# Scan operands and semaphores of a stick-breaking attention step: second operand from SBUF instead of PSUM

**Profiler page.** The page is one execution under the profiler, slowest core; times in us unless marked ns, Lnnn a source line. Parts: engine busy times, 40 slices in busy tenths (PEclk is TensorE's granted clock), DMA queues, the critical chain, the costliest instruction groups (busy, mean ns, idle before and its releaser), DMA issues. The chain is left out here.

```text
span 2346.8 us, 30065 instructions
## 1 busy us (share of the span) xinstructions
PE 2312.3 (99%) x10928; PEld 1905.4 (81%) x10928; DVE 1444.3 (62%) x1682; ACT 1060.1 (45%) x1659; POOL 1198.6 (51%) x819
## 2 busy tenths in 40 slices
PE   8999999999999999999999999999999999999998
PEld 5888888888777888888788888888888777888887
DVE  6566652764497456458887787723854595366366
ACT  4555542443375254331466666632342573255220
POOL 1555543874366344535465565644763555445331
PEclk9999999999999999999999999999999999999999
DMA  5544422123213412364354544322134124312442
GB/s 202 192 156 154 128 106 94 54 81 126 94 59 108 140 54 63 112 251 159 102 161 135 162 153 130 113 90 77 54 118 137 44 62 130 126 54 77 143 171 81
DMA packets 99186, 273.19 MB, mean 116 GB/s; under 512 B 9312, under 2 KB 30944, under 8 KB 98016
## 3 DMA queue, kind: packets, MB, share of 16 engines
q1 hardware_dynamic: 97600, 266.56, 34.4%
q10 hardware_dynamic: 1440, 4.72, 0.6%
HBM read 208.33 MB, written 62.91 MB: 116 GB/s over the span
## 5 line engine op out<-in xcount | busy, mean ns | idle before, releaser
L2166 POOL TENSOR_TENSOR WLS<-SR,WHS 128x512 fp32r<-128x512 f32 x264 | 410.8, 1575 | 158.8 <-ACT WHS L1050 152.4
L724 PE MATMUL J<-XBH,WHS 128*128 128x512 f32 x1152 | 453.6, 394 | 2.6 <-ACT ST L1132 2.0
L726 PE MATMUL J<-XBH,WLS 128*128 128x512 f32 x1152 | 449.3, 390 | 0.0
L725 PE MATMUL J<-XBL,WHS 128*128 128x512 f32 x1152 | 448.9, 390 | 0.0
L724 PE MATMUL J<-XBH,WH 128*128 128x512 f32 x864 | 342.6, 396 | 2.6 <-DVE XBL L1582 1.7
L726 PE MATMUL J<-XBH,WL 128*128 128x512 f32 x864 | 337.0, 390 | 0.0
L725 PE MATMUL J<-XBL,WH 128*128 128x512 f32 x864 | 336.8, 390 | 0.0
L724 PEld LDWEIGHTS J<-XBH,WHS 128*128 128x128 f32 x1152 | 216.4, 188 | 49.6 <-ACT ST L1132 3.2
L726 PEld LDWEIGHTS J<-XBH,WLS 128*128 128x128 f32 x1152 | 216.2, 188 | 45.9
L725 PEld LDWEIGHTS J<-XBL,WHS 128*128 128x128 f32 x1152 | 216.5, 188 | 43.0
L2209 POOL TENSOR_TENSOR REST<-REST,SHARE 128x512 f32<-128x512 f32 (+3 forms) x160 | 168.0, 1051 | 157.0 <-DVE REST L1770 150.4
(11 more groups left out here) (331 smaller groups left out, 4815.3 us busy)
## 6 DMA issues: line engine op xcount, KB each, us to landing
RAW<-w SPq DMA_DIRECT2D x144, 512.0 KB, 3.8
pk_m<-MB SPq DMA_DIRECT2D x56, 512.0 KB, 5.1
MB<-pk_m SPq DMA_DIRECT2D x48, 512.0 KB, 3.9
KC<-pk_k SPq DMA_DIRECT2D x40, 512.0 KB, 5.3
VC<-pk_v SPq DMA_DIRECT2D x40, 512.0 KB, 4.5
BRAW<-w SPq DMA_DIRECT2D x64, 256.0 KB, 5.1
XRAW<-xt SPq DMA_DIRECT2D x8, 1024.0 KB, 13.0
pk_v<-STL SPq DMA_DIRECT2D x16, 512.0 KB, 5.1
```

The costliest lines, as they stand in the source:

```text
L724: nc.tensor.matmul(to, wh, xh, start=first, stop=True, skip_group_check=True)
L725: nc.tensor.matmul(to, wh, xl, start=False, stop=True, skip_group_check=True)
L726: return nc.tensor.matmul(to, wl, xh, start=False, stop=True, skip_group_check=True)
L2166: low = G_.tensor_tensor(WLS[:, k, :], SR[:, k, :], WHS[:, k, :].bitcast(F32), ALU.subtract)
```

**Timings so far.**

- time, median of 3: 2348.51 us (2347.98 to 2348.64)
- profiled execution: 2348.64 us, span 2346.8 us
- TensorE busy: 2312.3 us, 99%
- VectorE busy: 1444.3 us, 62%
- ScalarE busy: 1060.1 us, 45%
- GpSimd busy: 1198.6 us, 51%
- granted TensorE clock: 0.999

**Computes.**

```python
z = jnp.einsum('bhqd,bhnkd->bhqnk', q_blk, k_pre) * scale
log_1m = jnp.where(valid, jax.nn.log_sigmoid(-z), 0.0)
within = jnp.einsum('bhqnk,kj->bhqnj', log_1m, suffix)
totals = jnp.sum(log_1m, axis=-1)
later = lax.cumsum(totals, axis=3, reverse=True) - totals
w = jnp.where(valid, jnp.exp(jax.nn.log_sigmoid(z) + within + later[..., None]), 0.0)
o = jnp.einsum('bhqnk,bhnkd->bhqd', w.astype(v.dtype), v_pre)
```

**Patch.** The scan's second operand was element 0 of the score bank in PSUM, repeated, with the operation bypass; it becomes KEEP itself, with the operation min. As the running product of factors between 0 and 1 is never above the last factor, min leaves it as it is. The first sigmoid gets a semaphore of its own (rest_done), and the scan waits for that one instead of the second sigmoid's. The matmuls that write a score bank anew wait for the second sigmoid of two steps earlier instead of the scan of two steps earlier, since the scan no longer reads the bank. The number of instructions is the same.

```diff
--- before.py
+++ after.py
@@ -312,7 +312,7 @@
         k_in, v_in = [sem(f"k_in{i}") for i in range(2)], sem("v_in")
         y_back = sem("y_back")
         v_tr, v_hi, v_blk = sem("v_tr"), sem("v_hi"), sem("v_blk")
-        z_done, z_masked, share_done = sem("z_done"), sem("z_masked"), sem("share_done")
+        z_done, z_masked, rest_done, share_done = sem("z_done"), sem("z_masked"), sem("rest_done"), sem("share_done")
         scan_done, w_done, ones_made = sem("scan_done"), sem("w_done"), sem("ones_made")
         wt_done, wt_hi, wt_lo, pv_done = sem("wt_done"), sem("wt_hi"), sem("wt_lo"), sem("pv_done")
 
@@ -832,7 +832,7 @@
                     wait_if(pe, row_free, 2 * TB * half)
                 if j == 0:
                     pe.wait_ge(k_in[n % 2], 16 * (n // 2 + 1))
-                wait_if(pe, scan_done, gs - 1)
+                wait_if(pe, share_done, gs - 1)
                 q = slice(c * C + j * P, c * C + (j + 1) * P)
                 pass3(ZB[gs % 2][:, 0:C - a], (QH[:, q], QL[:, q]), (KC[n % 2][:, 0, a:C], KC[n % 2][:, 1, a:C]), True
                       ).then_inc(z_done, 1)
@@ -1242,7 +1242,7 @@
                 n = C - a
                 wait_if(act, scan_done, gs - 1)
                 nc.scalar.activation(KEEP[:, gs % 2, 1:n + 1], ZB[gs % 2][:, 0:n], ACT.Sigmoid, scale=-1.0
-                                     )
+                                     ).then_inc(rest_done, 1)
                 wait_if(act, w_done, gs - 1)
                 nc.scalar.activation(SHARE[gs % 2][:, 0:n], ZB[gs % 2][:, 0:n], ACT.Sigmoid).then_inc(share_done, 1)
 
@@ -1762,14 +1762,14 @@
 
                 gs = first_step(half, h) + s
                 c, k, j, a, diag, end = STEPS[half][s]
-                dve.wait_ge(share_done, gs + 1)
+                dve.wait_ge(rest_done, gs + 1)
                 n, before = C - a, C - STEPS[half][s - BLOCKS][3]
                 if h == 0 and s < 2:
                     dve.wait_ge(ones_made, half + 1)
                 wait_if(dve, wt_done, gs - BLOCKS + 1)
-                V_.tensor_tensor_scan(REST[:, j, 0:n + 1], KEEP[:, gs % 2, 0:n + 1], ZB[gs % 2][:, 0:1].broadcast_to([P, n + 1]),
-                                      1.0 if diag else REST[:, j, before:before + 1], ALU.mult, ALU.bypass
-                                      ).then_inc(scan_done, 1)
+                g = KEEP[:, gs % 2, 0:n + 1]
+                V_.tensor_tensor_scan(REST[:, j, 0:n + 1], g, g, 1.0 if diag else REST[:, j, before:before + 1], ALU.mult,
+                                      ALU.min).then_inc(scan_done, 1)
 
             def turned_lo(half, h, s):
 
```

**After the run.** The kernel now needs 0.72% more time.

The changed kernel takes 2365.91 us (median of 6 runs, 2363.5 to 2369.81) against 2348.57 us for the kernel before: ratio 1.0072, 95% interval 1.0061 to 1.0083. It is 17.3 us slower.

A forecast was written before the change was run, and what follows sets the result against it. TensorE was taken to bound the kernel, busy for 331.9 of 340 us in the second attention stretch. A loss of 10 us less a gain of 4 gave plus 6 us: 2354 us, range 2344 to 2370 us.

The forecast's parts named there:

- The direction: Whole kernel: chances 0.53 for slower by over 0.2%, 0.33 for within 0.2%, 0.14 for faster by over 0.2%.
- The size: Whole kernel: 10 us of added time reaching TensorE, less 4 us gained, gives plus 6 us.
- the share of the added time that reaches TensorE: Second attention stretch: a tenth of the 96 us added on VectorE and GpSimd reaches TensorE, 10 us.
- the 96 us: Second attention stretch: up to 29 us more for VectorE over 112 scans, and 67 us lost by GpSimd.
- The length of a contended scan: Attention scan of 513 beside GpSimd work: 513/1024 x 3.07 = 1.54 us, 0.26 us more than before.
- subtractions: GpSimd beside recurrent scans: 512 wide, 1.29 us alone, 2.68 us beside one; another lost 2.03 - 1.29 = 0.74 us.
- The gain: TensorE's wait ahead of a new score tile, 5.2 us in 10 waits: about 5.2 us gainable, 4 counted.
- The path of the loss: Second attention stretch: both engines still fit into 340 us, but products come later, and shares and score tiles wait for them.

**Why the prediction had the direction and undersized the loss.**

The main cause of the 17.3 us: a scan with two SBUF operands and a GpSimd instruction that reads SBUF do not run side by side; the one that begins second waits for the other. Full-length scans (512 keys) grow from 1.28 to 1.73 us on average and up to 2.38 us, GpSimd's products of the scan's result and the share, 512 wide, from 1185 to 1467 ns, and the two engines are busy for 57 and 58 us longer. With GpSimd's attention work replaced by writes that read nothing, the same change took 2341.8 us against 2346.3 us for the kernel before with the same replacement: 4.6 us less.

- **The direction.** It was forecast slower, from the scan of the gated recurrence, which has two SBUF operands and varies from 2.35 to 3.08 us, while the attention's scan with one PSUM operand stays at 1.27 to 1.28 us beside GpSimd work. That held: with a second operand from SBUF, even one repeated element, the attention's scans vary from 1.27 to 2.38 us, and in the second attention stretch VectorE rose from 264.5 to 296.6 of 340 us.
- **The size, 6 us forecast and 17.3 measured.** The step that failed is the share of the added time that reaches TensorE. It was put at a tenth of the 96 us that VectorE and GpSimd were to lose in the second attention stretch, a guess that no row carried. With the new operands alone, without the new semaphores, the two engines were busy for 99 us longer together over the whole kernel, and it lost 27.9 us: more than a quarter. The range given, 2344 to 2370 us, holds the measured 2365.9, but its sum, 2354, came to a third of the loss. A longer step on VectorE without contention, made by an added instruction of 426 ns in PSUM, cost 13.3 us by itself.
- **The 96 us, close by luck.** In the second stretch the scans were to cost VectorE 29 us more and GpSimd 67. In the changed kernel the 112 scans of the stretch took 48 us more (128.5 to 176.5) and the 164 GpSimd instructions beside them 40 us more (191.0 to 231.1). The sum, 88, is near 96 because one term was too small and the other too large.
- **The length of a contended scan, 1.54 us forecast, 1.73 us on average.** It was scaled by length from the recurrent scan's median of 3.07 us, as if contention slowed each element. The trace shows a wait instead, for the rest of what the other engine is doing, so a scan's growth does not go with its length: scans of 385 went from 953 to 1408 ns and those of 257 from 688 to 1141, as much as those of 513, and those of 129 by 96 ns only (420 to 516). The trace of the kernel before had shown it: two GpSimd sums that began inside recurrent scans (the forecast calls them subtractions) took 2.68 and 2.03 us, and both ended 1.09 to 1.10 us after the scan did, though one had met 1.59 us of its scan and the other 0.93.
- **The gain, 4 us forecast.** TensorE's waits for the scan, 5.2 us before, did vanish. With GpSimd's attention work replaced by writes in both kernels, and so without the contention, the gain was 4.6 us (2346.3 to 2341.8 us). Beside the contention the new semaphores are worth more: with the operands alone the kernel took 2376.5 us, with semaphores and operands 2365.9, so they give 10.6 us back.
- **The path of the loss.** It was forecast by way of late products, late shares and late score tiles. Shares did wait for products (32.1 us in 43 waits in the changed kernel), but score tiles hardly waited for shares (0.8 us). TensorE was held mainly by the low parts of the transposed weights, which VectorE makes behind its scans: 8.8 us in 9 waits where the kernel before shows none, and for 2.1 us by late products directly. TensorE's waits in the list, but for the one on a transfer at the start, rose from 19.9 to 31.6 us, 11.7 of the 17.3. Its busy time rose by 5.3 us for the same number of matmuls (2312.3 to 2317.6); why is not shown.

The Trainium skill, in "SBUF — State Buffer", section "Who interferes with whom", says that a VectorE instruction with two SBUF inputs contends with a GpSimd instruction that reads SBUF, not with one that only writes it. The section "Summary: rules for kernel authors" of the same page says that the second one to issue is blocked until the first finishes. The runs agree: a scan of 2.32 us beside a product that began 0.05 us ahead of it, scans of at most 1.29 us beside writes.

**What to carry to other kernels.**

Before an operand moves from PSUM to SBUF, count the SBUF inputs of the VectorE instruction and look in the timeline for GpSimd instructions beside it: here the second input cost 0.45 us a full-length scan (1.28 to 1.73), and an operand that the operation ignores cost as much as one that it uses. Price such a collision as a wait for the rest of the other engine's instruction, on both sides, and not as a rate; and where an engine already fills 78% of a stretch with dense runs in it, as VectorE did here, expect a good part of the added time to reach the path: here more than a quarter of it (27.9 of 99 us). When a change holds a gain and a loss, run the gain with the loss taken away: the earlier start of the scan and the earlier release of the score bank were together worth 4.6 us once GpSimd no longer read.

**What the runs showed of the hardware that was not expected.**

- Beside GpSimd's reads, the wait goes by where the second row operand lies. In the kernel before the scan reads KEEP and an initial value, both from SBUF, and one PSUM element repeated, and stays between 1265 and 1285 ns beside GpSimd's work. One SBUF element repeated, which the operation ignores, gives scans up to 2381 ns.
- Writes by GpSimd leave such a scan alone: eight writes of 64 columns (0.76 us) beside a scan of 1.29 us, and the median scan at 1282 ns.
- An instruction on 256 columns within PSUM took 426 ns and left GpSimd's products of 512 at 1189 ns (1185 before).
